# Shared products for the two directions in a triangular inverse, and roots and reciprocals with tokens on partitions

### Which function is being tuned?

```
x += 0.5 * g1 * SwiGLU_1(mod(RMSNorm(x)))
x += gm * W_o( sum_b sigmoid(g_b) * W_br_b(branch_b) )
x += 0.5 * g2 * SwiGLU_2(mod(RMSNorm(x)))
```

```
y = xf * lax.rsqrt(jnp.mean(xf * xf, axis=-1, keepdims=True) + NORM_EPS)
kk = kk / jnp.maximum(jnp.sqrt(jnp.sum(kk * kk, axis=-1, keepdims=True)), 1e-12)
```

```
sa = jnp.einsum('bhvk,bhk->bhv', S, kk_t)
S = (S * w_t[:, :, None, :] - sa[..., None] * (kk_t * a_t)[:, :, None, :] + v_t[..., None] * k_t[:, :, None, :])
```

### What was edited?

Units are grouped anew: a group holds two forward and the two backward units of the same pair. At level m, the forward mask is zero but in rows of the first and columns of the second half of each block pair, the backward one the other way round; both go into one matrix `Nm` of four instead of eight tiles, and one product serves a forward and a backward unit, its moving side taking the columns in blocks of 2^m by turns from both T (`own`). Transposes remain one for each unit (now from level 1 on); ScalarE copies half of their columns (`other`) to `Qt`, the second product is shared as well, and VectorE adds 256 instead of 512 columns. Masks are made at half width; GpSimd signals once a level, and writes the identity's halves into T ahead of each round (`eye_ready`). The running sums go to level 1, the exponentials behind levels 1 and 2, the value factors behind levels 2 and 3, the key factors behind 4 and 5. The sums of squares are taken as columns with tokens on partitions (`by_token`), so that roots and reciprocals are of 3, 6 or 12 columns; products with a broadcast stationary side and the identity as moving side (`to_features`) bring them back as rows in PSUM. Products with `rinv` read PSUM. The diff, cut to its core:

```diff
+GROUPS = [[2 * g, 2 * g + 1, 4 + 2 * g, 5 + 2 * g] for g in range(2)]
...
+        def own(at, w, n):
+            return bass.AP(T.tensor, T.offset + at * P, [T.ap[0], [2 * w, n * 64 // w], [4 * P + w, 2], [1, w]])
+        def other(grp, w):
+            v = ps[:, 6 + grp, :]
+            return bass.AP(v.tensor, v.offset, [v.ap[0], [2 * w, 128 // w], [2 * P + w, 2], [1, w]])
+        def own_even(at):
+            return bass.AP(T.tensor, T.offset + at * P, [T.ap[0], [P, 2], [2, 64], [4 * P + 1, 2]])
+        def turned(at, n):
+            return bass.AP(Tt.tensor, Tt.offset + at * P, [Tt.ap[0], [P, n], [4 * P + 64, 2], [1, 64]])
+        def blocks(ap, w):
+            return ap.rearrange("p (k h c) -> p k h c", h=2, c=w)
...
+                for j in range(3):
+                    last = mm(out[:, j:j + 1], src[:, j * P:(j + 1) * P], ones[:, 0:1],
+                              start=start and j == 0, stop=stop and j == 2)
+                return last
+            def to_features(out, src):
+                for j in range(3):
+                    last = mm(out[:, j * P:(j + 1) * P], src[:, j:j + 1].broadcast_to([P, P]), ident,
+                              start=True, stop=True)
+                return last
...
-                    mm(ps[:, bank, 0:TOK], ones, sq_sum, start=True, stop=False)
+                    by_token(ps[:, bank, 0:3], sq_sum, True, False)
...
+            def spread_root(layer, n, bank=6):
+                pe.wait_ge(recip_ready.sem, recip_ready.at(layer, n + 1))
+                to_features(ps[:, bank, P:P + TOK], recip).then_inc(rinv_psum.sem, 1)
...
                         sumsq(layer, n, parts=(1,))
-                    else:
+                    if c == min(count, 1):
+                        spread_root(layer, n)
+                    if c:
...
+            spread_root(0, 0, 2)
...
+                    if q == 2:
+                        pe.wait_ge(mla_recip.sem, mla_recip.at(layer, 1))
+                        for z in range(2):
+                            last = to_features(ps[:, 1 + z, 0:TOK], mla_recips[:, 3 * z:3 * z + 3])
+                        last.then_inc(mla_rinv.sem, 1)
...
-                for p in range(2):
-                    last = mm(ps[:, 2 + p, 0:TOK], block, oT[0][:, p, :], start=True, stop=True)
+                for j in range(3):
+                    for p in range(2):
+                        last = mm(ps[:, 2, 4 * j:4 * j + 4], oT[0][:, p, j * P:(j + 1) * P], C("heads", 4)[:, p, :],
+                                  start=p == 0, stop=p == 1)
...
+                pe.wait_ge(kkrecip_ready.sem, kkrecip_ready.at(layer, 1))
+                for j in range(3):
+                    for hd in range(HEADS):
+                        o = 64 * (hd % 2)
+                        last = mm(ps[o:o + 64, 2 + hd // 2, j * P:(j + 1) * P],
+                                  kk_recips[:, 4 * j + hd:4 * j + hd + 1].broadcast_to([P, 64]), ident,
+                                  start=True, stop=True)
+                last.then_inc(kkrinv_psum.sem, 1)
+                pe.wait_ge(kk_done.sem, kk_done.at(layer, 1))
...
+                                pe.wait_ge(level0_masked.sem, level0_masked.at(layer, 2 * rd + 2))
                             else:
-                                pe.wait_ge(level_masked.sem, level_masked.at(layer, lev1(rd, m, grp)))
+                                pe.wait_ge(level_masked.sem, level_masked.at(layer, rd * (LEVELS - 1) + m))
                                 pe.wait_ge(t_ready.sem, t_ready.at(layer, lev(rd, m - 1, grp)))
...
+                            for q in range(2):
+                                out, j = ps[:, 2 + grp, q * P:(q + 1) * P], 2 * grp + q
...
+                                    last = nc.tensor.transpose(out, Nm[:, 0, j, :], ident)
...
+                                    last = mm(out, Nm[:, m % 2, j, :], own(j, 1 << m, 1), start=True, stop=True)
...
+                            if m:
                                 for q in range(4):
                                     last = nc.tensor.transpose(ps[:, 6 + grp, q * P:(q + 1) * P],
-                                                               T[:, 4 * grp + q, :], ident)
+                                                               T[:, GROUPS[grp][(q + 2) % 4], :], ident)
                                 last.then_inc(turn_psum.sem, 1)
...
                                           V[:, tiles[d], 256 + hd * 64:256 + hd * 64 + 64],
                                           G[:, u, 0, :], start=rd == 0 and u < 2, stop=u >= 6)
                             last.then_inc(f_psum.sem, 1)
+                            if rd < 2:
+                                running_sums(rd + 1)
...
-                            running_sums(rd + 1)
...
+                            pe.wait_ge(tt_ready.sem, tt_ready.at(layer, lev1(rd, m, grp)))
+                            for q in range(2):
+                                out, j = ps[:, 2 + grp, q * P:(q + 1) * P], 2 * grp + q
...
+                                    last = mm(out, Qt[:, j, :], X[:, j, :], start=True, stop=True)
...
+                                    last = mm(out, X[:, j, :], turned(j, 1), start=True, stop=True)
...
+                A(root, ps[:, bank, 0:3], ACT.Sqrt, bias=eps6, scale=1.0 / D).then_inc(root_ready.sem, 1)
...
+                            sl = slice(2 * grp, 2 * grp + 2)
+                            A(X[:, sl, :].rearrange("p a b -> p (a b)"), ps[:, 2 + grp, 0:256],
                               ACT.Copy).then_inc(x_ready.sem, 1)
...
+                            act.wait_ge(turn_psum.sem, turn_psum.at(layer, lev1(rd, m, grp)))
+                            if m < LEVELS - 1:
+                                A(blocks(Qt[:, sl, :].rearrange("p a b -> p (a b)"), 1 << m), other(grp, 1 << m),
                                   ACT.Copy).then_inc(tt_ready.sem, 1)
-                        if rd < 2 and m in (3, 4):
-                            decays(rd + 1, (m - 3,))
+                            else:
+                                A(Tt.rearrange("p (s j) c -> p s (j c)", s=2)[:, :, 256 * grp:256 * grp + 256],
+                                  ps[:, 6 + grp, :].rearrange("p (s x) -> p s x", s=2),
+                                  ACT.Copy).then_inc(tt_ready.sem, 1)
+                        if rd < 2 and m in (1, 2):
+                            decays(rd + 1, (m - 1,))
...
+                v.reciprocal(recip, root).then_inc(recip_ready.sem, 1)
...
+                if dst is hA:
+                    dve.wait_ge(rinv_psum.sem, rinv_psum.at(layer, n + 1))
...
+                        v.tensor_tensor(htmp[:, t % 3, :], x[:, t, :],
+                                        ps[:, bank, P:P + TOK] if dst is hA else rinv[:, :], ALU.mult
                                         ).then_inc(h_scaled.sem, 1)
...
+                v.tensor_copy(rinv[:, :], ps[:, 6, P:P + TOK])
...
+                v.reciprocal(mla_recips, mla_roots).then_inc(mla_recip.sem, 1)
+                dve.wait_ge(mla_rinv.sem, mla_rinv.at(layer, 1))
...
-                                           in1=prod[:, 0, :], op0=ALU.mult, op1=ALU.mult)
+                                           in1=ps[:, 1, 0:TOK], op0=ALU.mult, op1=ALU.mult)
...
-                v.tensor_scalar(root2, ps[:, 2:4, 0:TOK], 1e-24, None, ALU.max).then_inc(kkmax_ready.sem, 1)
+                v.tensor_scalar(kk_roots, ps[:, 2, 0:12], 1e-24, None, ALU.max).then_inc(kkmax_ready.sem, 1)
                 dve.wait_ge(kkroot_ready.sem, kkroot_ready.at(layer, 1))
-                v.reciprocal(root2, root2)
-                dve.drain()
-                v.tensor_tensor(kk[:, :, :], kk[:, :, :], root2, ALU.mult)
+                v.reciprocal(kk_recips, kk_roots).then_inc(kkrecip_ready.sem, 1)
+                dve.wait_ge(kkrinv_psum.sem, kkrinv_psum.at(layer, 1))
+                v.tensor_tensor(kk[:, :, :], kk[:, :, :], ps[:, 2:4, 0:TOK], ALU.mult).then_inc(kk_done.sem, 1)
...
+                    if d == 1:
+                        last.then_inc(factors_ready.sem, 1)
                 def value_factors(rd, d):
+                    dve.wait_ge(exps_ready.sem, exps_ready.at(layer, 2 * rd + d + 1))
...
                 for d in range(2):
+                    value_factors(0, d)
                     key_factors(0, d)
-                    value_factors(0, d)
...
-                            v.tensor_tensor(Nm[:, 0, u - 3:u + 1, :], G[:, u - 3:u + 1, 2, :],
-                                            bcast(C(f"level{d}", P)[:, 0, :], 4), ALU.mult
+                            half = lambda ap: ap.rearrange("p j (k h) -> p j k h", h=2)[:, :, :, 1 - d]
+                            v.tensor_tensor(half(Nm[:, 0, :, :]), half(G[:, u - 3:u + 1, 2, :]),
+                                            half(bcast(C(f"level{d}", P)[:, 0, :], 4)), ALU.mult
...
+                                dve.wait_ge(eye_ready.sem, eye_ready.at(layer, rd + 1))
```

(33 more changed lines are left out.)

127 lines of the change are left out of this document (42 added, 85 removed).

### What did one profiled run look like?

How to read it: one execution, slowest core, us unless ns; L and a number is a source line. 1 busy time by engine, 2 the same in 40 slices (tenths; PEclk the granted TensorE clock), 3 DMA queues, 4 the chain that set the end, 5 groups by cost and what they waited for, 6 DMA issues and landing times.

```text
span 2337.0 us, 32712 instructions
## 1 busy us (share of the span) xinstructions
PE 2179.5 (93%) x13152; PEld 1958.8 (84%) x13152; DVE 1119.6 (48%) x1769; ACT 847.6 (36%) x1378; POOL 161.9 (7%) x150
## 2 busy tenths in 40 slices
PE   5999999898998998999989999898898899899997
PEld 3999989556877887999979999794577888899997
DVE  3334444665555444444444444537556444544444
ACT  4333344343324324333343333433422432443333
POOL 1000012002220000000000000200022200100001
PEclk9999999999999999999989999998989999999999
DMA  7545443241103345333343334431500033332322
GB/s 286 211 179 195 174 175 127 90 170 53 39 37 126 145 169 209 109 137 124 116 163 115 133 134 169 186 127 63 196 3 1 1 126 144 126 107 100 144 103 77
DMA packets 43960, 297.42 MB, mean 127 GB/s; under 512 B 4864, under 2 KB 6208, under 8 KB 14528
## 3 DMA queue, kind: packets, MB, share of 16 engines
q1 hardware_dynamic: 42336, 294.83, 34.2%
q10 hardware_dynamic: 1504, 0.95, 0.1%
HBM read 293.23 MB, written 2.52 MB: 127 GB/s over the span
## 4 chain that ended last, share of the span: by engine, by line
PE 84%; DVE 8%; ACT 3%; issue 2%; DVEq 1%; DMA 1%; ACTq 1%; POOLq 0%
PE ps L455 21%; PE ps L457 21%; PE ps L456 21%; PE ps L796 3%; PE ps L941 3%; PE ps L860 2%; PE ps L498 2%; PE ps L724 1%; DVE w_lo L1262 1%; PE ps L802 1%; DVE big L1522 1%; ACT tmp L993 1%; DMA ring<-wstream 1%; PE ps L779 1%; PE ps L693 1%
## 5 line engine op out<-in xcount | busy, mean ns | idle before, releaser
L1262 DVE TENSOR_TENSOR w_lo<-ring,w_hi 128x1024 fp32r<-128x1024 f32 (+3 forms) x408 | 456.4, 1120 | 809.2 <-ACT w_hi L1012 808.8
L1012 ACT ACTIVATE w_hi<-ring 128x1024 fp32r<-128x1024 f32 (+3 forms) x408 | 395.4, 970 | 764.4 <-PE ps L457 761.7
L455 PE MATMUL ps<-hA_hi,w_hi 128*128 128x384 f32 x1776 | 609.9, 343 | 27.7 <-DVE hA_lo L1248 16.0
L456 PE MATMUL ps<-hA_lo,w_hi 128*128 128x384 f32 x1776 | 603.1, 340 | 0.0
L457 PE MATMUL ps<-hA_hi,w_lo 128*128 128x384 f32 x1776 | 602.7, 339 | 0.0
L455 PEld LDWEIGHTS ps<-hA_hi,w_hi 128*128 128x128 f32 x1776 | 338.2, 190 | 45.9 <-issue 36.7
L456 PEld LDWEIGHTS ps<-hA_lo,w_hi 128*128 128x128 f32 x1776 | 338.6, 191 | 0.3
L457 PEld LDWEIGHTS ps<-hA_hi,w_lo 128*128 128x128 f32 x1776 | 338.2, 190 | 0.0
L455 PE MATMUL ps<-hid_hi,w_hi 128*128 128x384 f32 x704 | 237.0, 337 | 0.0
L457 PE MATMUL ps<-hid_hi,w_lo 128*128 128x384 f32 x704 | 236.9, 336 | 0.0
L456 PE MATMUL ps<-hid_lo,w_hi 128*128 128x384 f32 x704 | 236.9, 336 | 0.0
(11 more groups left out here) (235 smaller groups left out, 2472.0 us busy)
## 6 DMA issues: line engine op xcount, KB each, us to landing
ring<-wstream SPq DMA_DIRECT2D x224, 1024.0 KB, 4.8
ring<-wstream SPq DMA_DIRECT2D x64, 704.0 KB, 4.1
small<-small_d SPq DMA_DIRECT2D x2, 3976.0 KB, 13.9
const<-const_d SPq DMA_DIRECT2D x1, 1992.0 KB, 8.7
x<-x_d SPq DMA_DIRECT2D x1, 1536.0 KB, 14.8
out_y<-x SPq DMA_DIRECT2D x1, 1536.0 KB, 5.1
const<-const_d SPq DMA_DIRECT2D x1, 450.0 KB, 3.6
out_k<-big ACTq DMA_DIRECT2D x2, 128.0 KB, 2.4
```

The costliest lines, as they stand in the source:

```text
L455: mm(out, stat_[0], mov[0], start=start, stop=False)
L456: mm(out, stat_[0], mov[1], start=False, stop=False)
L1012: A(w_hi[:, m % 2, 0:c1 - c0], ring[:, slot, c0:c1], ACT.Copy).then_inc(hi_ready.sem, 1)
L1262: v.tensor_tensor(w_lo[:, m % 2, 0:c1 - c0], ring[:, slot, c0:c1], w_hi[:, m % 2, 0:c1 - c0], ALU.subtract).then_inc(split_ready.sem, 1)
```

### How long did it take before?

| | |
|---|---|
| median of three runs | 2342.08 us |
| profiled execution | 2338.83 us |
| its span | 2337.0 us |
| TensorE busy | 93% |
| VectorE, ScalarE, GpSimd busy | 48%, 36%, 7% |
| mean granted TensorE clock | 0.964 |

### What did the forecast say?

TensorE issue bounds the inverse's levels, VectorE the head of a round. Inverse -71.3, identity halves +3.4, norms -3.6, kk +2.6: -68.9 from 2338.83, giving 2270 us; bounds 2254 to 2286 (0.68), range 2254 to 2304 (0.83).

### Faster or slower?

Change in run time: -2.7%.

The changed kernel takes 2277.8 us (median of four runs, 2275.1 to 2279.9) against 2339.9 for the kernel before on the same chip: ratio 0.973, 95% interval 0.9708 to 0.9752. The profiled execution took 2275.11 us with a span of 2273.3, so it gained 63.7 us on the one of before, where 68.9 were forecast and 2270 us named; 2277.8 lies in the range.

What follows compares the result with a forecast made beforehand.

Steps and rivals of the forecast that it cites:

- The level: Triangular inverse: a level takes 2.94 us instead of 4.66, for five levels -8.6; with levels 1 and 6, -9.4 a round.
- The head: Start of a round: half-width level-0 masks take 1.15 us instead of 1.79, twice, -1.3 a round.
- clock term: Transposes behind the last mask: 2.55 us mostly at 1.2 GHz, 1.3 if the clock stays up; half taken, -0.65 a round.
- The identity halves: GpSimd's writing of them, exposed in round 0: two operations of 0.86 us, +1.7, twice, +3.4 (ends 0 and 4).
- The norms: Four with condition blocks and the prologue gain nothing; layer 1's n2 -1.65, the last norm -2.0; -3.6 in all.
- MLA: Reciprocal shortened, but the spread waits behind value products: VectorE's scaling ends at 437.9 instead of 438.9, -1.0, not -4.8.
- kk: Spread queued behind ScalarE's last copy on TensorE, first score at 474.75 instead of 473.75: +1.3 us a layer, +2.6.
- 0.5 by smaller sums: In kk's chain: ScalarE's last copy done 0.5 us earlier by smaller sums, besides 1.0 earlier by MLA.
- Rival A: Reads or writes in pieces cost up to twice the time in the inverse: 2286 to 2316 us, about 2295; chance 0.20.
- B: Rival: GpSimd's two masks per level pace the inverse, slower than before; at 2.6 us each 2361; chance 0.04.
- C: Rival: clock at 1.2 GHz in the inverse, since transposes don't count as activity: about 2400 us; chance 0.03.
- D: Rival: the norm part alone fails to pay, kk's spread at its upper end, nothing in the norms: 2276 us.

Runs made afterwards that it cites:

- e12: Changed kernel with kk's reciprocal as before, masks apart, idle times filled; ScalarE's last copy of a level made in two halves: 2257.2 us, ratio 0.9654.
- e5: On e3, GpSimd's level-1 masks start after VectorE's level-0 mask of the same direction, not together with it: 2253.3 us, ratio 0.9644.
- e11: Identity halves written twice, on e12's kernel without the split copy; profiled once: running sums to first Gram product 8.32 and 8.33 us against 8.00.
- e1: Only the inverse changed against the kernel before, roots and reciprocals as they were: 2273.0 us, ratio 0.9719.
- e4: Changed kernel with the 24 passes that spread kk's reciprocals moved ahead of the kn products: 2277.7 us, ratio 0.9743.
- e2: Only roots and reciprocals (norms, MLA, kk) changed against the kernel before, the inverse as it was: 2341.4 us, ratio 1.0016.
- e3: Changed kernel with only kk's root and reciprocal put back as before: 2266.6 us, ratio 0.9700.

### Why was the prediction right, step by step?

**The level (2.94).** Measured 3.06. The issue up to the second products is 1.84 (577.69 to 579.53) where I had 1.80. I had two chains from there. Over the copy: ScalarE starts at 579.73 and ends at 580.11, and the second group of second products starts at 580.26 (the same view as above, from 580.2):

```profile
580.26 0.68 PE L912 MATMUL ps<-big 128*128 128x128 f32 x4
```

From there pass follows pass up to the next first product at 580.78. Over the add: it runs from 580.18 to 580.60, 0.18 before 580.78. So both end together, 3.09 after the level's own start, where I had 2.94 and 2.90. What was mis-sized is TensorE's reaction. I took 0.06, as read behind a mask in the earlier trace rows (it is 0.06 there in the changed kernel too, 602.77 to 602.83); behind the copy it is 0.15, and the first pass after it takes 0.19 and not 0.11. At some 0.12 a level for thirty levels that is 3.6 us. e12 bears it out from the other side: with the copy's chain shortened, the add's holds the level at 3.06. From the first products of level 1 to the next Gram product a round lost 9.62 and 9.34 us (40.13 to 30.51, 40.85 to 31.51), where -9.4 and -0.5 were forecast.

**The head.** The mask was forecast at 1.15 and took 1.10. From Gram product to first products round 1 lost 2.56 (13.10 to 10.54) and round 2 1.92 (12.46 to 10.54), against 1.95: the transposes ran at the full clock, the warm end of my clock term. In round 0 of layer 0 the same stretch grew from 13.74 to 14.34, since its Gram products ran at 0.65 (548.8 to 557.0) where they had 0.82 (542.5 to 551.0). So the clock term was real, but its sign differed from round to round; e5 shows that some 4 us more lay in it.

**The identity halves.** Forecast +3.4, measured +0.45 for two layers. I took a copy to last as long as a multiply (0.86; it took 0.55) and to hold up everything behind it; it lengthens two of VectorE's multiplies by 0.21 and 0.13, and e11 has that again. That is 3 us too much, and the rounds, slower than forecast by about as much, hid it: that the sum came out at -67.4 against -67.9 is luck, since two errors of 3 us cancelled.

**The norms.** Where four gaps were forecast at nothing, the changed kernel has +1.8 (n1 of layer 0, whose weight block lands at 348.89 instead of 346.55) and small gains at the others. With e1 to e4 beside them, the stretch over n1 of layer 0 took 151.1, 150.9 (old roots) and 152.9, 152.7, 151.0, 152.5 (new): the landing of that block decides, as I argued from the earlier trace rows, and it isn't the same in every execution. Layer 1's n2 gave 1.07 of 1.65 (the spread with its two reactions cost 1.5 there instead of 0.9), the last norm 1.84 of 2.0 (4.20 to 2.36 from its second sum to the first scaling). **MLA** gave 1.06 a layer of 1.0: the step that turned 4.8 into 1.0 is the best of the text.

**kk, the term that was too small.** The chain behind ScalarE's last copy came as read: I had 2.65 us from the copy's end to the first score (472.1 to 474.75), and it took 2.68 (474.89 to 477.57). "The attention's first passage absorbs part" held too. The first maximum came 0.5 us behind the first score (473.75) in the kernel before and comes 1.8 behind it now, and at the same clock attention is no longer than with the old way:

```profile
474.25 0.29 DVE L1454 TENSOR_REDUCE stat<-ps 128x1 f32<-128x128 f32 x1
```

What failed is "0.5 by smaller sums": from the start of kk's sums to the next product it is 1.33 or 2.55 us, by the clock, where it was 1.37 or 2.69, so 0.0 to 0.1 was gained. With the 0.8 ahead of the copy, kk and MLA together cost 2.3 us a layer in the mean of all profiles (3.4 less MLA's 1.06), 4.6 for both, where +2.6 was forecast. The first pair of profiles shows +8.2; the rest is the clock in attention and ahead of it, which in layer 1 of the changed kernel was 0.69 from 1575 to 1586 and 0.61 from 1590 to 1600. And nothing was bought with it: the reciprocal of 4.95 us had lain beside copies that last longer.

**The sums of the text.** The ends named for the single terms add up to 2257 and 2280, not to the 2254 and 2286 given as bounds; nothing hangs on the difference. Rival A's +10 for the head masks has no working: twice 1.15 in six rounds is 6.9.

**The rivals.** A: no engine took twice the time; the most is 0.12 for 0.11 on TensorE at level 1 and 0.63 for 0.42 on VectorE at level 0. B: GpSimd's two masks of a level take 1.41 together in 3.06, so it paces nothing. C: with 0.87 us of transposes in 3.06 the clock of levels 4 to 6 is 1.00. What the Trainium skill says of transposes (TensorE: Matmul & The Clock Gate, Part 4: PE-mode transpose) costs nothing in this mixture; a stage of transposes alone wasn't tried. D was nearly the truth: the norm part without kk is worth 1 to 4 us by the ratios, not apart from zero, and with kk it is a loss or nothing (e2: 1.0000 to 1.0031).

### What carries over to other kernels?

Shortening a long instruction that runs beside other work buys nothing, and its replacement may add a queue place on the engine that does bind: first find who waits for its end. Look at what a second engine does at the same moment as the instruction on the path: one changed wait of GpSimd (e5) was worth 0.0056 of the time, 13 us. And price a change in a stage whose clock moves by many passages of several versions, compared at the same clock, not by one pair of profiles: the pair here put 2.3 us a layer on the attention that the other profiles take back.

### What the hardware did that I had not expected

- GpSimd holds back only some of VectorE's instructions. Beside its mask, level-0 masks (both inputs in SBUF) took 1.10 instead of 0.43, and beside its copies factors took 0.62 and 0.54 instead of 0.41; Gram masks, with one input in PSUM, took 1.28 for two beside the whole of a GpSimd mask (e5, 592.83), 0.64 each, as elsewhere.
- After waits of 2.14 and 3.12 us at the head of a round the clock averaged 0.73 or 0.85 over the next 11.3 us in 17 of 36 profiled rounds and 1.00 in the others; after waits of 1.30 and 1.76 it was 1.00 in all 36. Which of the 36 it hits, no run explains.
- TensorE's first pass started 0.06 us after VectorE's mask had ended, but 0.15 us after ScalarE's copy in the same kernel.
- The same 444 products and transposes of attention took 59.4 to 70.3 us, and executions of one kernel spread by up to 20 us (e4, 2266.3 to 2285.9).
- Split weight products of 384 columns start every 173.3 ns in some stretches and every 176.7 ns in others at a granted clock of 0.99 to 1.00, not in the same stretches in each kernel. In e3 the last feed-forward layer ran mostly at 176.7 and took 2.6 us longer than in the changed kernel. The windows of 120 us within it, e3 and then the changed kernel, have 681 and 693 passes, both busy throughout at a clock of 1.00. No run explains it:

```profile
2120.00:2240.00 120.00, 120.00 (x681) 1.00 0.29 101
```

```profile
2120.00:2240.00 120.00, 120.00 (x693) 1.00 0.33 118
```
